# Latent gates of two head pairs in one 512-column accumulator, and a new order of some low halves

### Which function is being tuned?

```python
def mla_layer(h, ...):                      # layer A, 16 heads
    u = rms_norm(h, ln) @ w_in              # [q latent 512 | kv latent 512 | k_pe 64 | gate 2048]
    q = rms_norm(rms_norm(c_q, ln_q) @ w_q_up, g_q)      # 192 per head, rope on 64
    kv = rms_norm(c_kv, ln_kv) @ w_kv_up                 # keys 128 and values 128 per head
    o = causal softmax attention(q, k, v)
    return h + (o * silu(gate)) @ w_o
# layer B: keys and values from rms_norm(stream), three dilated branches,
# h + (o * silu(gate)) @ w_o
```

### What was edited?

The gates of two latent pairs are now one fill of 512 columns, in 8 steps of 2 row blocks each, where each pair had a fill of 256 columns in 4 steps of 4 row blocks. Gates always use half 1 of the accumulator; keys and queries share half 0. A pair's steps are now keys, keys, gate, gate, query, query, gate, gate. The first two gate steps move in front of the pairs, beside the transposes of the query latent and the rotary key, so the last pair has 6 steps, and its attention is interleaved with two more output steps. Beside that: the second input step is split in halves as the first was, two low halves of the stream are made one place earlier at the start of layer B, and in the last output projection the gates of a unit are applied one step ahead of its place and three of the last places (10, 11, 12) become 11, 12, 13.

```diff
+FIRST_GATES = 2
+MLA_0 = IN_STEPS + FIRST_GATES
+LAST_STEPS = MLA_STEPS - FIRST_GATES
+OUT_A_0 = MLA_0 + MLA_STEPS * (PAIRS - 1) + LAST_STEPS
+GATE_FILLS = PAIRS // 2
+KEYS_QUERIES, GATES = range(2)
...
+def after_pairs(k):
+
+    return (PAIRS - 1, 1, LAST_STEPS + k) if k < FIRST_GATES else (PAIRS, 0, k - FIRST_GATES)
+
+
+B_LAST_SLOTS = [0, 1, 3, 5, 7, 9, 11, 12, 13]
...
+            def mla_pair(i, steps):
+                for s in range(steps):
+                    if s < 2:
+                        load((i, MLA_STEPS), MLA_0 + s, w_kv[i, s], STEP)
+                    elif s in (4, 5):
+                        load((i, MLA_STEPS), MLA_0 + s, w_q[i, s - 4], Q_STEP)
+                    else:
+                        load((i, MLA_STEPS), MLA_0 + s, w_gate[i, s - 2 if s < 4 else s - 4], STEP)
+
+            with sp.Fori(0, PAIRS - 1) as i:
+                mla_pair(i, MLA_STEPS)
+            mla_pair(PAIRS - 1, LAST_STEPS)
...
+            def mla_gate_tanhs(i):
+
+                act.wait_ge(slot_used, i * MLA_STEPS + (MLA_0 + 4))
+                for t in range(TILES):
+                    last = nc.scalar.activation(gate[:, :, t], acc[:, GATES, t].rearrange("p (r d) -> p r d", r=2),
+                                                ACT.Tanh, scale=r_half[:, t:t + 1])
+                last.then_inc(gate_tanh, 1)
...
+            def mla_gates(fill):
+
+                dve.wait_ge(gate_tanh, fill + 1)
+                for t in range(TILES):
+                    last = nc.vector.scalar_tensor_tensor(out=gate[:, :, t], in0=gate[:, :, t], scalar=1.0,
+                                                          in1=acc[:, GATES, t].rearrange("p (r d) -> p r d", r=2),
+                                                          op0=ALU.add, op1=ALU.mult)
+                last.then_inc(gate_step, 1)
+                dve.wait_ge(gate_step, fill + 1)
+                for t in range(TILES):
+                    last = nc.vector.tensor_scalar(gate[:, :, t], gate[:, :, t], r_half[:, t:t + 1], None, ALU.mult)
+                last.then_inc(gate_done, 1)
...
+                        lows((i, MLA_STEPS), MLA_0 + 5, Q_STEP)
+                    if s == 4 and par:
+                        mla_gates(fill)
+                    mla_attend(i, par, s, later, fill)
                     if s == 1:
                         mla_key_sums(i)
                     if s == 6:
-                        gates(i, gate[:, par], (par + MLA_FILL_0 + 1) % 2)
-                    if s == 7:
+                        mla_query_rows(i, par)
+                        lows((i, MLA_STEPS), MLA_0 + 9)
+                        mla_query_rotate(i)
+                    if s == 5:
                         mla_query_sums(i)
                     elif s != 1:
-                        lows((i, MLA_STEPS), MLA_0 + 4 + s, Q_STEP if s in (2, 3) else STEP)
-
-            mla_pair(0, 0, 0)
-            mla_pair(1, 1, 1)
-            with dve.Fori(0, (PAIRS - 2) // 2) as t:
-                mla_pair(t * 2 + 2, 0, 2)
-                mla_pair(t * 2 + 3, 1, 2)
+                        lows((i, MLA_STEPS), MLA_0 + 4 + s, Q_STEP if s == 0 else STEP)
...
-                    if not attend and s in (1, 2):
-                        stream_lows(HALF_FILLS - 3 + s)
+                    if not attend and s == 1:
+                        stream_lows(HALF_FILLS - 2)
+                        stream_lows(HALF_FILLS - 1)
...
+                if k + 1 in B_LAST_SLOTS:
+                    b_gates(PAIRS, B_LAST_SLOTS.index(k + 1))
                 if k in B_LAST_SLOTS:
-                    b_gates(PAIRS, B_LAST_SLOTS.index(k))
                     b_attend(PAIRS, B_LAST_SLOTS.index(k), 1)
...
+                pe.wait_ge(first_x_hi, n + 1)
+                pe.wait_ge(first_hi, n + 1)
+                for a, b in ((0, 0), (1, 0), (0, 1)):
+                    if a:
+                        pe.wait_ge(first_x, n + 1)
+                    if b:
+                        pe.wait_ge(first_lo, n + 1)
+                    for t in range(TILES):
+                        nc.tensor.matmul(acc[:, 0, t], xa[a][:, 2 * n, t * P:(t + 1) * P], w[b][:, n, 0:LORA],
+                                         start=n == 0 and (a, b) == (0, 0), stop=False)
+                pe.wait_ge(x_ready, n + 1)
+                use_step(n, n)
                 for t in range(TILES):
-                    nc.tensor.matmul(acc[:, 0, t], xa[a][:, 0, t * P:(t + 1) * P], w[b][:, 0, 0:LORA],
-                                     start=(a, b) == (0, 0), stop=False)
-            pe.wait_ge(x_ready, 1)
-            use_step(0, 0)
-            for t in range(TILES):
-                last = three(acc[:, 0, t], lambda a: xa[a][:, 1, t * P:(t + 1) * P], lambda b: w[b][:, 0, LORA:2 * LORA],
-                             False, False)
-            last.then_inc(slot_used, 1)
-            for n in range(1, IN_STEPS - 1):
+                    last = three(acc[:, 0, t], lambda a: xa[a][:, 2 * n + 1, t * P:(t + 1) * P],
+                                 lambda b: w[b][:, n, LORA:2 * LORA], False, False)
+                last.then_inc(slot_used, 1)
+            for n in range(2, IN_STEPS - 1):
...
+            def mla_gate(n, static_n, g):
+
+                project(n, static_n, 1, GATES, xa, 2 * (g % 8), 2, 512, g % 8 == 0, g % 8 == 7)
+
+            pe.wait_ge(rows_ready, 2)
+            mla_gate(IN_STEPS, IN_STEPS, 0)
...
-                fill = par + MLA_FILL_0
-                for s in range(MLA_STEPS):
-                    if s == 0:
-                        if later:
-                            pe.wait_ge(gate_step, i)
-                        else:
-                            pe.wait_ge(rows_ready, 2)
-                    if s == 2:
-                        if later:
-                            pe.wait_ge(rot_step, i * 2)
-                    if s == 6:
+                for s in range(steps):
+                    if s == 0 and later:
+                        pe.wait_ge(rot_step, i * 2)
+                    if s == 4:
                         pe.wait_ge(rows_ready, i * 2 + (MLA_CHAIN_0 + 1))
                         pe.wait_ge(v_act, i + 1)
+                    if s == 6 and par:
+                        pe.wait_ge(gate_step, i // 2 + 1)
                     if s < 2:
-                        project(n, MLA_0 + s, 1, fill % 2, latents[0], 2 * s, 2, 512, s == 0, s == 1)
-                    elif s < 6:
-                        project(n, MLA_0 + s, 1, (fill + 1) % 2, xa, 4 * (s - 2), 4, 256, s == 2, s == 5)
+                        project(n, MLA_0 + s, 1, KEYS_QUERIES, latents[0], 2 * s, 2, 512, s == 0, s == 1)
+                    elif s in (4, 5):
+                        project(n, MLA_0 + s, 1, KEYS_QUERIES, latents[1], 2 * (s - 4), 2, 384, s == 4, s == 5)
                     else:
-                        project(n, MLA_0 + s, 1, fill % 2, latents[1], 2 * (s - 6), 2, 384, s == 6, s == 7)
+                        mla_gate(n, MLA_0 + s, 4 * i + (s if s < 4 else s - 2))
...
-    w_gate = np.stack([slots(gate_cols[:, i * 256:(i + 1) * 256], 4) for i in range(PAIRS)])
+    gate_steps = np.concatenate([slots(gate_cols[:, i * 512:(i + 1) * 512], 2) for i in range(GATE_FILLS)])
+    w_gate_first = gate_steps[0:FIRST_GATES]
+    w_gate = np.concatenate([gate_steps[FIRST_GATES:], gate_steps[0:FIRST_GATES]]).reshape(PAIRS, 4, P, STEP)
```

More of the change, by code:

```diff
@@ L40 @@
 IN_STEPS = 2 * 8 + 1
-MLA_0 = IN_STEPS
-OUT_A_0 = MLA_0 + MLA_STEPS * PAIRS
+FIRST_GATES = 2
[4 more added lines that the diff above has]
+KEYS_QUERIES, GATES = range(2)
 B_0 = OUT_A_0 + OUT_STEPS
@@ L110, in b_units @@
     return [(stage, s - 2 - stage) for stage in (3, 2, 1, 0) if 0 <= s - 2 - stage < UNITS]
-B_LAST_SLOTS = [0, 1, 3, 5, 7, 9, 10, 11, 12]
+def after_pairs(k):
+    return (PAIRS - 1, 1, LAST_STEPS + k) if k < FIRST_GATES else (PAIRS, 0, k - FIRST_GATES)
+B_LAST_SLOTS = [0, 1, 3, 5, 7, 9, 11, 12, 13]
 def token_order():
@@ L141, with build_program @@
 assert _at <= N_PHASE
-def build_program(nc, xT, x_later, x_tok, identity, consts, alibis, gains, w_in, w_pe, w_kv, w_gate, w_q, w_out_a, w_b, w_out_b, out_tok):
+def build_program(nc, xT, x_later, x_tok, identity, consts, alibis, gains, w_in, w_pe, w_kv, w_gate_first, w_gate, w_q, w_out_a, w_b, w_out_b, out_tok):
     ctx = ExitStack()
@@ L361, in _ @@
             load(16, 16, w_pe, KC * ROPE)
+            for n in range(IN_STEPS, MLA_0):
+                load(n, n, w_gate_first[n - IN_STEPS], STEP)
             for m in range(2 * TILES):
@@ L542, in _ @@
             nc.scalar.activation(w[0][:, 0, STEP // 2:STEP], raw[:, 0, STEP // 2:STEP], ACT.Copy).then_inc(hi_ready, 1)
-            for n in range(1, 4):
+            act.wait_ge(x_loaded[1], 16)
+            nc.scalar.activation(xa[0][:, 2], x_chunk(2), ACT.Copy, scale=gn("a_ln")[:, 2:3]).then_inc(first_x_hi, 1)
+            act.wait_ge(raw_full[1], 16)
+            nc.scalar.activation(w[0][:, 1, 0:STEP // 2], raw[:, 1, 0:STEP // 2], ACT.Copy).then_inc(first_hi, 1)
```

(149 more changed lines are left out.)

### What did one profiled run look like?

The page is one execution under the profiler, slowest core; times in us unless marked ns, Lnnn a source line. Parts: engine busy times, 40 slices in busy tenths (PEclk is TensorE's granted clock), DMA queues, the critical chain, the costliest instruction groups (busy, mean ns, idle before and its releaser), DMA issues.

```text
span 1430.3 us, 20925 instructions
## 1 busy us (share of the span) xinstructions
PE 1421.6 (99%) x7224; PEld 1209.5 (85%) x7224; DVE 854.3 (60%) x1336; ACT 707.8 (49%) x1055; POOL 105.4 (7%) x67
## 2 busy tenths in 40 slices
PE   9999999999999999999999999999999999999999
PEld 6899999988888888888888888888888888888887
DVE  6767767756655565565556556556555655555553
ACT  6556556546545445445445444444454444444442
POOL 0100000000010001000101100101010010010000
PEclk9999999999999999999999999999999999999999
DMA  9654444455555645644654564565555456455544
GB/s 348 215 168 137 139 159 140 149 199 177 189 182 187 192 148 172 196 160 164 193 178 150 189 191 151 172 199 166 162 182 190 148 181 195 154 176 192 162 162 147
DMA packets 71222, 252.44 MB, mean 176 GB/s; under 512 B 7904, under 2 KB 8288, under 8 KB 71136
## 3 DMA queue, kind: packets, MB, share of 16 engines
q1 hardware_dynamic: 70704, 249.95, 53.5%
q10 hardware_dynamic: 432, 1.31, 0.2%
HBM read 249.14 MB, written 2.10 MB: 176 GB/s over the span
## 4 chain that ended last, share of the span: by engine, by line
PE 95%; DVE 1%; issue 1%; DMA 1%; ACT 1%; POOL 0%; SPq 0%; POOLq 0%; ACTq 0%
PE acc L1182 85%; PE turn L1214 3%; PE pv_bank L1440 1%; PE score L1423 1%; PE score L1418 1%; PE pv_bank L1444 1%; DVE w_lo L756 1%; PE pv_bank L1226 1%; PE score L1313 1%; PE score L1315 1%; DMA raw<-in_w_in 1%; PE turn L1299 0%; ACT w_hi L455 0%; DVE xa_lo L911 0%; DMA gain<-in_gains 0%
## 5 line engine op out<-in xcount | busy, mean ns | idle before, releaser
L756 DVE TENSOR_TENSOR w_lo<-raw,w_hi 128x1024 fp32r<-128x1024 f32 x464 | 576.0, 1247 | 426.8 <-ACT w_hi L455 426.3
L455 ACT ACTIVATE w_hi<-raw 128x1024 fp32r<-128x1024 f32 x464 | 483.4, 1050 | 303.2 <-PE acc L1182 290.5
L1182 PE MATMUL acc<-w_hi,xa_hi 128*128 128x512 f32 (+1 forms) x1086 | 405.1, 373 | 0.7 <-DVE w_lo L756 0.6
L1182 PE MATMUL acc<-w_hi,xa_lo 128*128 128x512 f32 (+1 forms) x1086 | 396.7, 365 | 0.0
L1182 PE MATMUL acc<-w_lo,xa_hi 128*128 128x512 f32 (+1 forms) x1086 | 395.6, 364 | 0.0
L1182 PE MATMUL acc<-w_hi,xb_hi 128*128 128x512 f32 (+1 forms) x640 | 250.3, 391 | 0.5 <-DVE xb_lo L765 0.5
L1182 PE MATMUL acc<-w_hi,xb_lo 128*128 128x512 f32 (+1 forms) x640 | 246.0, 384 | 0.0
L1182 PE MATMUL acc<-w_lo,xb_hi 128*128 128x512 f32 (+1 forms) x640 | 245.6, 384 | 0.0
L1182 PEld LDWEIGHTS acc<-w_hi,xa_lo 128*128 128x128 f32 x1086 | 204.7, 188 | 33.3
L1182 PEld LDWEIGHTS acc<-w_hi,xa_hi 128*128 128x128 f32 x1086 | 204.9, 189 | 32.3 <-issue 1.5
L1182 PEld LDWEIGHTS acc<-w_lo,xa_hi 128*128 128x128 f32 x1086 | 205.1, 189 | 30.7
(11 more groups left out here) (173 smaller groups left out, 1039.2 us busy)
## 6 DMA issues: line engine op xcount, KB each, us to landing
raw<-in_w_b SPq DMA_DIRECT2D x320, 512.0 KB, 3.9
raw<-in_w_gate SPq DMA_DIRECT2D x32, 512.0 KB, 4.0
raw<-in_w_out_a SPq DMA_DIRECT2D x32, 512.0 KB, 3.5
raw<-in_w_out_b SPq DMA_DIRECT2D x32, 512.0 KB, 3.4
raw<-in_w_kv SPq DMA_DIRECT2D x16, 512.0 KB, 3.4
raw<-in_w_in SPq DMA_DIRECT2D x15, 512.0 KB, 6.7
raw<-in_w_q SPq DMA_DIRECT2D x16, 384.0 KB, 3.0
res<-in_x_tok SPq DMA_DIRECT2D x4, 512.0 KB, 8.0
```

The source lines that it names most:

```text
L455: nc.scalar.activation(w[0][:, s, 0:width], raw[:, s, 0:width], ACT.Copy).then_inc(hi_ready, 1)
L756: nc.vector.tensor_tensor(w[1][:, s, 0:width], raw[:, s, 0:width], w[0][:, s, 0:width].bitcast(F32), ALU.subtract).then_inc(lo_ready, 1)
L1182: last = nc.tensor.matmul(out, x(a), y(b), start=start and k == 0, stop=stop and k == 2, **more)
```

### What were the times without the change?

| | |
|---|---|
| time, median of 3 (lowest to highest) | 1431.67 us (1431.59 to 1432.07) |
| the profiled execution: its time, its span | 1432.05 us, 1430.3 us |
| TensorE matmul busy | 1421.6 us (99%) |
| TensorE weight load busy | 1209.5 us (85%) |
| VectorE busy | 854.3 us (60%) |
| ScalarE busy | 707.8 us (49%) |
| GpSimd busy | 105.4 us (7%) |
| TensorE's wait for the second input step's low half (w_lo) | 0.6 us, once |
| mean transfer rate | 176 GB/s |

### What was predicted before the run?

TensorE, busy 99% of the span, was taken to bound the kernel. Gains of 4.2 (gates), 2.2 (end), 0.5 (layer B) and 0.3 us (kernel start), less 0.3 us for waits, made 6.9 us: 1424.8 us, range 1423.3 to 1427.0.

### Faster or slower?

Slower: a run takes 0.74% more time than it did.

The kernel became slower: 1442.49 us median (1440.55 to 1443.55, 4 runs) against 1431.79 us (1431.59 to 1432.07, 4 runs), a ratio of 1.0074 with a 95% interval of 1.0061 to 1.0087. The profiled execution took 1441.47 us with a span of 1439.7 us. The forecast was 1424.8 us, 17.7 us less.

The account below looks back on a forecast made before the run.

Parts of the forecast that it names:

- the price of what the change adds: Latent stage: keys wait until queries' rows are scaled; 0.3 us lost in the first pair and at gate handovers.
- The gates' gain: Latent gate steps: 12 matmuls of 512 columns replace 24 of 256, saving 0.14 us a step, counted as 4.2 us.
- The last output projection: At the end: moving two late pieces one step covers TensorE waits of 0.76 and 1.40 us, gaining 2.2 us.
- The start of layer B: TensorE's wait for a low half of the stream goes when it is made one place earlier, gaining 0.5 us.
- The start of the kernel: Splitting the second input step shrinks a 0.6 us wait, but ScalarE and VectorE are later for the third: 0.3 us.

Follow-up runs that it names:

- the kernel with the outside parts alone: Kernel before with only the changes outside the latent stage (second input step, two stream low halves, last output projection): 1428.23 us, ratio 0.9974.

### Why was the prediction wrong?

The forecast was 1424.8 us; the time was 1442.49 us.

**The step that failed** was the price of what the change adds. The forecast looked for it at the accumulator half that keys and queries now share, found that the queries' chain of about 6 us fits behind two gate steps, and counted 0.3 us for all new waits. The shared half was never waited for. The new waits came elsewhere: 11.1 us of them, and 6.0 us of slow clock behind them. What was overlooked is where the gates' own work was put. Before, each pair's gates took VectorE 1.3 us (0.68 and 0.62 us), right behind the mask of a unit, and ScalarE's tanhs 0.82 us:

```profile
158.37 0.82 ACT L579 ACTIVATE gate<-acc,r_half 128x256 f32<-128x256 f32 x2
...
161.83 0.41 DVE L834 CUSTOM_DVE_ANT_0 prob<-score,phase 128x256 f32<-128x256 f32 x1
...
162.36 0.68 DVE L893 SCALAR_TENSOR_TENSOR gate<-gate,acc 128x512 f32<-128x512 f32 x1
163.07 0.62 DVE L897 TENSOR_SCALAR gate<-gate,r_half 128x256 f32<-128x256 f32 x2
```

Two pairs' gates come in one piece: 2.2 us on VectorE, directly ahead of the mask of the pair's second unit, and 1.26 us on ScalarE, directly ahead of the weight half that VectorE needs before it gets to either.

The new order of steps also took room from the softmax. In the kernel before, a gate step of 2.9 us stood between the scores of the second unit and its transpose; now a query step of 2.1 us stands there. From the end of the scores to the transpose the kernel before has 2.9 us (153.49 to 156.42 us):

```profile
152.90 0.59 PE L1315 MATMUL score<-kT,qT 128*128 128x256 f32 x2
...
156.42 0.38 PE L1214 MATMUL turn<-ident,prob 128*128 128x128 f32 x2
```

The changed kernel would have 2.15 us without its wait, as it has with both orders mended (155.89 to 158.04 us). These 0.8 us are part of the 2.77 us by an estimate from the two traces; no run tried the step order by itself.

**The main cause** is that this piece of work holds up the softmax on which TensorE's next transpose depends. TensorE stood 2.77 us in each of four pairs, 11.1 us in all. With VectorE's mask moved ahead of the gate work and nothing else changed, each wait fell to 0.65 us and the kernel took 1427.71 us, 14.8 us less. With ScalarE's weight half moved ahead of the tanhs and nothing else changed, each wait fell to 1.6 us and it took 1431.26 us. With both it took 1424.01 us and TensorE waited nowhere in the latent stage. So both orders had a share, 2.1 and 1.1 us of each wait, with VectorE's the larger. Each is less than the 2.77 us and both together are more, so either alone leaves a wait and both leave none.

**The clock made it worse.** The profiled execution of the changed kernel took 17.6 us more than that of the kernel with both orders mended (1441.47 and 1423.86 us); the waits are 11.1 us of that. The chain of the changed kernel (start us, us, what) has the first 12 matmuls behind each of the four waits:

```profile
107.37 2.77 PE acc L1236 x12
...
165.15 4.92 PE acc L1236 x12
...
224.62 4.24 PE acc L1236 x12
...
283.87 3.69 PE acc L1236 x12
```

The first is at full clock; the others are 2.15, 1.47 and 0.92 us longer. The turn and scores between wait and matmuls took 0.88 us behind the first wait and 1.54, 0.98 and 1.54 us behind the others. Together that is 6.0 us of work at the low clock beyond its time at the high one. A wait at full clock costs a little more than its shown length. In the kernel with both orders mended, from the last product with the values ahead of this transpose to the first output transpose behind it are 3.64 us:

```profile
157.82 0.38 PE L1280 MATMUL pv_bank<-v,probT 128*128 128x128 f32 x2
158.04 0.38 PE L1268 MATMUL turn<-ident,prob 128*128 128x128 f32 x2
...
161.46 0.27 PE L1288 MATMUL og_bank<-ident,og 128*128 128x128 f32 x1
```

In the changed kernel the same distance is 6.64 us at the first wait, 3.0 us more for a wait of 2.77, and 9.44 us (160.46 to 169.90 us), 8.22 and 8.22 us at the others. The four together are 18.0 us more: 12.0 us for the waits and 6.0 us for the clock. The measured 17.6 us is less because the changed kernel's input steps happened to end 0.3 us earlier in its profiled execution. The granted clock was 0.83, 0.91 and 0.91 in the three stretches of 20 us. In the two runs with one order mended, where waits remained but the clock was 1.00, the kernel stood 3.7 and 7.25 us above the mended one with 2.6 and 6.5 us of waits: there a wait cost little beside itself, about 0.2 us each. The forecast had nothing on the clock, since no loss of it was in the trace of before. The Trainium skill, "TensorE: Matmul & The Clock Gate", Part 1, says that the throttled state is the default and activity releases it. The trace fits that: in the latent stage the clock fell only behind idle time of TensorE, and came back while it worked.

**The gates' gain was right in mechanism and size.** The forecast counted 0.14 us a step for half as many matmuls of twice the width. For 32 steps that is 4.5 us, where it wrote 4.4 us and then counted 4.2 us without a reason, so that the last digit agrees is luck. The difference between the kernel with the outside parts alone and the one with everything and both orders mended is 4.2 us.

**The last output projection** was forecast at 2.2 us from two waits of 0.76 and 1.40 us; both are gone, and the stage is 2.5 us shorter. **The start of layer B**: the wait of 0.5 us is gone, as forecast; between the two traces that place is 0.7 us shorter. **The start of the kernel** was forecast at 0.3 us, and that is neither confirmed nor refuted: the rows of the query latent, which TensorE needs next after the input steps, were ready at 58.01 us before and at 57.26 to 57.99 us in the profiled executions of the five kernels with the split, a gain between 0.02 and 0.75 us. In two of the five, one of them the kernel with the outside parts alone, TensorE waited 0.5 or 0.6 us at the third input step, the place where the forecast had ScalarE and VectorE late. All three together were forecast at 3.0 us, and measured alone they gave 3.6 us; in that profiled execution 2.5 us of it lie in the last output projection and 0.04 us at the start.

### What carries over to other kernels?

When two small pieces of side work are merged into one larger piece, the total falls a little (here from two times 1.3 us to 2.2 us on VectorE), but the longest time for which the engine is held grows (from 1.3 to 2.2 us). Price the merged piece against the slack of whatever stands next in that engine's program, not against the engine's busy share: VectorE was busy 59% of the span and idle 3.24 us just before it made TensorE wait. Put the work that another engine waits for first, and do the same on the engines that feed it. A new order of steps also changes how long the steps between two dependent pieces are: count that room again. In this kernel, where TensorE is busy 99% of the time, a gap of 2.77 us cost 3.0 us where the clock stayed up and 4.6 to 5.8 us where it fell, so a gap has to be priced with the clock behind it.

### What did the runs show of the hardware that was not expected?

- The clock fell behind three of four waits of equal length (2.77 us) and not behind the first; behind waits of 1.6 and 0.65 us it never fell in the profiled runs. Why the first wait was spared stays open. The time of the changed kernel also spread over 3.0 us (1440.55 to 1443.55), with a mean granted clock between 0.994 and 0.996 from run to run, where the three kernels with one or both orders mended spread over 0.7 to 0.8 us at 1.00.
- A matmul of 256 columns costs 0.120 us from start to start and one of 512 columns 0.228 to 0.229 us, so two of 256 cost 0.011 to 0.012 us more than one of 512. This small constant accounts for what the wider gates gain: 384 matmuls of 512 columns stand where 768 of 256 stood, which makes 4.2 to 4.6 us by this estimate, and 4.2 us were measured.
